# GpSimd's first loads without a wait for the pack of constants

### What does this kernel compute?

```python
def hyena_filter_fft(L, w1, b1, w2, b2, w3, b3, freq, decay):
    ...
    h = jnp.sin(fr[0] * (z @ w1.astype(F32) + b1.astype(F32)))
    h = jnp.sin(fr[1] * (h @ w2.astype(F32) + b2.astype(F32)))
    h = (h @ w3.astype(F32) + b3.astype(F32)).reshape(L, 2, HY_ORDER, D_HY)
    h = h * jnp.exp(-t[:, None, None, None] * jnp.abs(decay.astype(F32))[None])
    ...
    return jnp.fft.rfft(k, axis=0)

def block(x, mod, rope, state0, norms, mixer_p, ffn_p):
    ...
    h = rmsnorm(x, g_pre_m) * (1.0 + scale_m) + shift_m
    m, st = token_mixer(h, rope, state0, *mixer_p)
    x = x + (gate_m * rmsnorm(m, g_post_m)).astype(x.dtype)
    ...

mod_ctx = (jax.nn.silu(c_ctx) @ w_ada[l] + b_ada[l])[None, None, :]
```

### What was edited?

GpSimd no longer waits for the semaphore of `cpack` before it issues the four tables, the first four chunks of `w_ada`, and the clearing of `br`.

```diff
     def begin(self):
         q, at, up, fill, m, din = self.q, self.at, self.up, self.fill, self.m, self.din
         dma = self.pool.dma_start
-        q.wait_ge(*at("d_cpack"))
         dma(out=m.cfP[:], in_=din["cfP"].rearrange("p (t f) -> p t f", f=128)).then_inc(*fill("d_filtP", "cfP"))
         dma(out=m.sfP[:], in_=din["sfP"].rearrange("p (t f) -> p t f", f=128)).then_inc(*fill("d_filtP", "sfP"))
         dma(out=m.cfG[:], in_=din["cfG"].bitcast(BF16).rearrange("p (t f) -> p t f", f=512)).then_inc(*fill("d_filt", "cfG"))
```

### What did one profiled run look like?

The page is one execution under the profiler, slowest core; times in us unless marked ns, Lnnn a source line. Parts: engine busy times, 40 slices in busy tenths (PEclk is TensorE's granted clock), DMA queues, the critical chain, the costliest instruction groups (busy, mean ns, idle before and its releaser), DMA issues.

```text
span 2709.3 us, 38883 instructions; the slowest of 8 cores (2700.5 to 2709.3 us)
## 1 busy us (share of the span) xinstructions
PE 2621.0 (97%) x14932; PEld 1402.1 (52%) x14932; DVE 1358.0 (50%) x2850; ACT 960.9 (35%) x2003; POOL 195.1 (7%) x304
## 2 busy tenths in 40 slices
PE   7898999999999999999999999999999999999998
PEld 3555555555555555555554455555555555444443
DVE  6567576677888952122225655555555555101103
ACT  5565456553333311111123554444444444101001
POOL 3333000000000000000000000000000000000000
PEclk9888999999999999999999999999999999999999
DMA  9896566554445437332346333333333333767997
GB/s 217 184 208 152 107 124 123 116 113 110 100 108 123 107 56 131 64 70 48 70 114 192 130 63 63 62 59 58 58 60 63 63 63 63 161 111 130 220 188 184
DMA packets 65949, 300.51 MB, mean 111 GB/s; under 512 B 6145, under 2 KB 22055, under 8 KB 36200
## 3 DMA queue, kind: packets, MB, share of 16 engines
q0 software_dynamic: 31536, 208.88, 43.7%
q1 hardware_dynamic: 32888, 86.77, 9.5%
q10 hardware_dynamic: 1344, 2.38, 0.4%
HBM read 467.99 MB, written 36.77 MB: 186 GB/s over the span
## 4 chain that ended last, share of the span: by engine, by line
PE 88%; DVE 4%; DMA 4%; ACT 2%; issue 1%; ACTq 0%; DVEq 0%; SPq 0%; POOLq 0%
PE pb L740 52%; PE pb L1306 13%; PE pb L932 10%; PE pb L1243 5%; DMA ring<-wdn 1%; PE pb L818 1%; PE pb L782 1%; DMA adec0x<-dscr 1%; PE pb L1136 1%; PE pb L1135 1%; PE pb L859 1%; DMA adec1x<-dscr 1%; PE pb L872 1%; PE pb L1076 0%; DVE f L2338 0%
## 5 line engine op out<-in xcount | busy, mean ns | idle before, releaser
L740 PE MATMUL pb<-h,ring 128*128 128x512 bf16 (+1 forms) x4224 | 762.3, 344 | 3.0 <-ACT uraw L1712 3.0
L740 PEld LDWEIGHTS pb<-h,ring 128*128 128x128 bf16 x4224 | 413.0, 98 | 351.4 <-issue 3.5
L740 PE MATMUL pb<-hT,ring 128*128 128x512 bf16 (+1 forms) x2304 | 433.7, 345 | 3.0 <-ACT raw1x L1570 2.4
L740 PEld LDWEIGHTS pb<-hT,ring 128*128 128x128 bf16 x2304 | 224.8, 98 | 191.2 <-issue 9.1
L932 PE MATMUL pb<-ring,hT 128*128 128x512 bf16 x1280 | 287.9, 379 | 0.0
L1306 PE MATMUL pb<-ring,actB 128*128 128x512 bf16 x1000 | 225.6, 382 | 4.6 <-DMA ring<-wdn 4.6
L932 PEld LDWEIGHTS pb<-ring,hT 128*128 128x128 bf16 x1280 | 122.1, 98 | 141.5 <-issue 7.2
L1306 PEld LDWEIGHTS pb<-ring,actB 128*128 128x128 bf16 x1000 | 98.4, 99 | 125.3 <-issue 9.6
L1712 ACT ACTIVATE uraw<-pb 128x512 f32<-128x512 f32 (+1 forms) x264 | 137.6, 521 | 62.1 <-DVE ob L2059 28.4
L1709 ACT ACTIVATE ob<-pb,cpack 128x512 f32<-128x512 f32 x132 | 81.4, 616 | 200.9 <-PE pb L740 200.9
L2059 DVE SCALAR_TENSOR_TENSOR ob<-uraw,cpack,ob 128x2 f32<-128x2 f32 (+1 forms) x176 | 146.8, 877 | 0.0
(11 more groups left out here) (410 smaller groups left out, 3460.9 us busy)
## 6 DMA issues: line engine op xcount, KB each, us to landing
ring<-wada POOLq DMA_DIRECT2D x48, 1024.0 KB, 9.9
ring<-wup POOLq DMA_DIRECT2D x44, 1024.0 KB, 8.2
ring<-wdn POOLq DMA_DIRECT2D x40, 1024.0 KB, 11.0
ring<-wqkvg POOLq DMA_DIRECT2D x16, 1024.0 KB, 14.1
ring<-wmg POOLq DMA_DIRECT2D x16, 1024.0 KB, 8.2
ring<-whyA POOLq DMA_DIRECT2D x8, 1024.0 KB, 15.3
half<-wmb POOLq DMA_DIRECT2D x16, 512.0 KB, 8.9
ring<-wout POOLq DMA_DIRECT2D x8, 1024.0 KB, 20.3
```

The costliest lines, as they stand in the source:

```text
L740: last = self.pe.matmul(out, l, x, start=(i == 0), stop=(i == len(pairs) - 1))
```

### How long did it take before?

| | |
|---|---|
| time, median of 3 runs | 2714.14 us (lowest 2711.19, highest 3194.56) |
| profiled execution: its time, its span | 2710.36 us, 2709.3 us |
| TensorE busy | 2621.0 us (97%) |
| VectorE busy | 1358.0 us (50%) |
| ScalarE busy | 960.9 us (35%) |
| GpSimd busy | 195.1 us (7%) |
| moved by the DMA engines | 300.51 MB, mean 111 GB/s |

### Faster or slower?

Change in run time: +0.58%.

The kernel became slower: 2726.26 us against 2715.3 us as medians of six runs each, and its ratio to the time before is 1.0058, with a 95% interval of 1.0042 to 1.0073. That is 15.7 us (0.0058 x 2715.3), with 11 to 20 us as the interval: clear of noise, and well within 2%. Medians of all runs hold some that fell in the chip's slower state, so the ratios, which leave those out, decide here.

The account below looks back on a forecast made before the run. The prediction saw no single binding engine at the start, but a chain of waits through zT, the filter network and the adec0x load. A 1 to 2 us gain against 1 to 3 us cost summed to about zero: 2714 us, range 2704 to 2724.

Parts of the forecast that it names:

- stays within 2%, given 0.97: Whole kernel: chance 0.97 of a time within 2%, 0.01 for faster and 0.02 for slower by over 2%.
- GpSimd's first issue comes about 6 us earlier: Kernel start: first issue near 1 us, not 7.10; nothing fetched is waited for in the first 40 us, so no gain there.
- A gain of 1 to 2 us: Queue ahead of the 16.27 us adec0x load at 54.80 us: earlier bytes gain 0 to 6 us, estimated 1 to 2.
- The shared DMA engines cost 1 to 3 us: Kernel start: about 6 MB share the DMA engines with SyncE's small loads (zT, cpack, decays), costing 1 to 3 us.
- The other side: Kernel start: big tables delay zT, decays and first x tile; filter network 10 us later, never regained, 2725 us; no separate chance.

### Why was the prediction wrong?

The forecast was no change, 2714 us with a range of 2704 to 2724; measured were 2726 us and a ratio of 1.0058 (1.0042 to 1.0073), about 15.7 us. That it stays within 2%, given 0.97, was right.

The main cause of the measured outcome is that SyncE's queue lost the DMA engines it had to itself in the first 12 us, so that the x tiles 0 and 1 and the store and load of the decays behind them landed after ScalarE wanted them. On core 0 of the kernel before, that queue moved 1.87 MB between 6 and 12 us with no byte of GpSimd's beside it; after, it moved 0.49 MB in the same stretch, and 0.50 to 0.65 MB in each 6 us up to 36 us. X tile 0 landed at 31.4 us in place of 13.8, x tile 1 at 40.9 in place of 17.2 (medians over the cores), while the kernel before read them at 24.2 and 31.5 us. ScalarE waited for both and for adec1, the decays of the second filter block, and by the first tile of that block, at 54 us, the kernel was 13.0 us late. With the tables still early and only the four weight chunks (4 MB) held until x tile 1 had landed, x tile 0 landed at 21.4 us and the kernel took 1.0012 times the time before (1.0001 to 1.0023). With GpSimd's wait put back and the x tiles issued 6 to 9 us late by SyncE itself, it took 1.0041 times (1.0024 to 1.0058).

Point by point:

- "GpSimd's first issue comes about 6 us earlier, and nothing that it fetches is waited for in the first 40 us, so nothing comes off the chain." Right: the issue moved from 7.10 to 1.56 us on the slowest cores, and the early landing of tables and chunks released nothing.
- "A gain of 1 to 2 us, since some of the queue ahead of the 16.27 us load of adec0 is gone." No gain came. On the slowest cores the load took 17.7 us from its issue to ScalarE's next start, at 84.21 us, against 16.3 before, at 71.09 us; ScalarE's wait for it went from 5.45 to 1.03 us on these two, but it lay between 0.5 and 9.4 us on seven cores after, against 4.8 to 6.9 before.
- "The shared DMA engines cost 1 to 3 us, through zT, cpack and the decays." This is the step that failed: the sharing cost about 15.7 us. What it named cost little: the filter network started half a microsecond later, and ScalarE's first read of cpack came at 8.26 us against 6.52 on the slowest cores, within its slack. What it left out was the rest of SyncE's queue: the x tiles, 2.1 MB, and behind them the store of the decays, for which SyncE stands still before it issues adec1 and the next x tiles. The x tiles had 10 and 14 us of slack before, and came 18 and 24 us later. The bytes in front were counted against the small loads that are read first, not against the x tiles and adec1 that are read at 24, 32 and 39 us. The prediction had itself read that the engines are full (share 1.04 from 10 to 20 us; its "from 10 us on" goes too far, the share is 0.50 from 300 us on), so GpSimd's earlier bytes had to push others back.
- "The other side: tables hold up zT, the decays and the first x tile together, the network starts 10 us later, 2725 us." The time is nearly that, in part by luck. Right were the late first x tile and that nothing later gives the loss back. The rest of the way was another: zT came half a microsecond late, the network started as much late and not 10 us, and it was mostly the chunks behind the tables that kept the x tiles late.
- The weight chunks' own early issue did nothing: with the tables early and the chunks issued at 9.76 us, where the kernel before had them, it took 1.0050 times the time before (1.0034 to 1.0066). The wait before the tables had kept most of GpSimd's 6 MB behind the x tiles, by holding the tables at the head of its queue: 1.06 MB of it had moved by 18 us on core 0, when both x tiles had landed.

What stays open is how the loss splits between the x tiles and adec1. Taking away adec1's trip through memory brought it to 1.0043 (1.0026 to 1.0060), not clear of noise from 1.0058, but adec1 still lay behind the x tiles in the same queue, and landed at 51 us. With the x tiles held back by SyncE, ScalarE read them only 2 and 4 us late, but adec1 was again not there before about 51 us, and the second filter block started 12.4 us late. The two are links of one queue. Open too is what the later rise of TensorE's clock adds (first at 40 to 78 us, against 32 to 38 before): the lag grew from 13.0 us at 54 us to 17.2 us at 248 us, and was 14.6 us near the end.

The Trainium skill, in "DMA: Bandwidth & Descriptors", section "Queues, rings and completion order", says that each DMA engine takes turns between the queues that hold work, packet by packet. The trace of core 0 after the change agrees in the count: 93 packets of GpSimd's queue to 99 of SyncE's between 18 and 24 us. Equal turns were not equal time there: GpSimd's took 70.1% of the engines and SyncE's 32.7%.

### What carries over to other kernels?

A wait that looks like a needless guard can be what orders two queues: before it is taken away, list every load that shares the DMA engines in the stretch, with its bytes, its landing and the time at which it is read, the large ones too. Bulk that is wanted late is best released by the landing of the bulk that is wanted soon; here one wait of GpSimd on x tile 1, ahead of the weight chunks, gave back 12 of 15 us. A small store or load issued behind megabytes on one queue costs what they cost, and an engine that waits for it stops everything it would issue next.

### What did the runs show of the hardware that was not expected?

- Two queues that moved as many packets did not get equal time. Between 18 and 24 us after the change, on core 0, GpSimd's packets took 0.72 us of an engine each (70.1% of 96 engine-us over 93) and SyncE's 0.32 us (32.7% over 99), at 7.8 and 6.3 KB a packet. Both together moved 225 GB/s, where SyncE's queue alone had moved 312 GB/s between 6 and 12 us before. The long packets came with the weight chunks and not with the sharing: in the kernel before, between 30 and 36 us, GpSimd's queue had 97.3% of the engines and its 127 packets took 0.74 us each. With the x tiles held back, 107 packets of each queue took 48.1% (GpSimd's) and 54.7% (SyncE's) between 18 and 24 us, when GpSimd's last table was still landing.
- GpSimd's first packets came much later where SyncE's queue was full. On core 0 of the kernel before, the first table was issued at 7.93 us, and no packet of GpSimd's queue moved before 12 us, while SyncE's queue took 96.8% of the engines. With the x tiles held back, the table was issued at 8.43 us and its first packets moved between 9 and 10 us.
- SyncE's issue of an x tile itself slowed from 0.36 to 0.99 us on core 0, and that of w3s1 (the weights of filter block 1) from 0.39 to 1.34 us, while GpSimd was issuing its own loads. That GpSimd's issuing is the reason is not shown: with the x tiles held back, x tile 0 was issued in 0.35 us at 12.93 us, beside GpSimd's last issues, and x tile 1 in 0.94 us at 13.32 us, after them.
